# First two layers: heads of three attention branches between chunks of projections and of gate-and-branch units

## The diff under test

The heads no longer run alone. The stick-breaking branch comes first: its projections lead, and its heads run between the nine chunks of the other projections. The sinks branch runs beside units 2 and 3, the causal branch beside units 0 and 1, a head's step after each half chunk (`next(filler)`). Units 4 and 5 follow alone. A softmax branch has two score banks, one bank for turned probabilities and one for outputs; units beside it use banks 4 to 7. The gate rows move from `probs` to the arena, the gate biases are loaded in three parts, and the chunks are laid out in the new order.

```diff
+    def softmax_beside(self, parts_of, v_of, ident, filler):
+
+
+        self.scores(0, parts_of(0))
+        self.scores(1, parts_of(1))
+        next(filler)
+        self.scores(0, parts_of(2))
+        self.scores(1, parts_of(3))
+        next(filler)
+        next(filler)
+        self.turn_probs(0, 2, ident)
+        next(filler)
+        for h in range(1, 8):
+            self.weigh(h - 1, v_of(h - 1), 2, (3, 3))
+            self.turn_probs(h % 4, 2, ident)
+            if h in (1, 3):
+                self.scores(0, parts_of(h + 3))
+                self.scores(1, parts_of(h + 4))
+            next(filler)
+        self.weigh(7, v_of(7), 2, (3, 3))
+        next(filler)
...
-A_QKV = [
...
+STICK_IN = [
+    ("turned", QB, 5), ("turned", QB + 2, 6), ("turned", KB, 7), ("turned", KB + 2, 5), ("rows", P, (6, 7))]
+QA0, QA1, KVA, QC0, QC1, KC0, KC1 = SOFTMAX_IN = [
+    ("turned", QA, 5), ("turned", QA + 2, 6), ("k and v", KA, 5),
+    ("turned", QC, 7), ("turned", QC + 2, 6), ("turned", KC, 5), ("turned", KC + 2, 7)]
+ROTATED_IN = dict(zip((QA, QA + 2, KA, QC, QC + 2, KC, KC + 2), (7, 6, 5, 7, 6, 5, 5)))
+VC = ("rows", P + 512, (6, 7))
+BIASES = {1: 5, 0: 0, 2: 13}
+GATE_ROWS, NORM_FINAL_ROW = 9, 17
...
-        hT = (m.hT_hi, m.hT_lo)
-        oT = (m.oT_hi, m.oT_lo)
 
         self.stay_warm()
         self.eng.wait_ge(m.nat_ready, w.next(m.nat_ready, 2))
         self.turn_rows(m.nat, (0, 1, 2, 3), ident)
         self.coming = {0, 2, 4, 6}
-
...
+        for job in STICK_IN:
+            self.inputs(job)
+        self.eng.wait_ge(m.copied, w.next(m.copied, 4))
+        self.stick_beside_inputs(rot)
 
         self.eng.wait_ge(m.roped, w.next(m.roped, 3))
-        self.softmax_heads(
+        self.softmax_beside(
             lambda h: [(a_tile(m, QA + h % 4)[(h // 4) * DH:(h // 4 + 1) * DH, :],
                         a_tile(m, KA)[(h // 4) * DH:(h // 4 + 1) * DH, :])],
-            lambda h: [a_v(m, t, (h // 4) * DH, (h // 4 + 1) * DH) for t in range(TT)], ident)
...
+            lambda h: [a_v(m, t, (h // 4) * DH, (h // 4 + 1) * DH) for t in range(TT)], ident,
+            itertools.chain(self.unit(2), self.unit(3)))
         self.eng.wait_ge(m.roped, w.next(m.roped, 4))
         self.eng.wait_ge(m.copied, w.next(m.copied, 2))
-        self.softmax_heads(
+        self.softmax_beside(
             lambda h: [(a_tile(m, QC + h // 2)[(h % 2) * DH:(h % 2 + 1) * DH, :],
                         a_tile(m, KC + h // 2)[(h % 2) * DH:(h % 2 + 1) * DH, :])],
-            lambda h: [a_v(m, t, P + 512 + h * DH, P + 512 + (h + 1) * DH) for t in range(TT)], ident)
-
-
+            lambda h: [a_v(m, t, P + 512 + h * DH, P + 512 + (h + 1) * DH) for t in range(TT)], ident,
+            itertools.chain(self.unit(0), self.unit(1)))
         self.eng.wait_ge(m.oT_ready, w.next(m.oT_ready))
-        for u in range(6):
...
+        for u, base in ((4, 0), (5, 4)):
+            for _ in self.unit(u, base):
+                pass
...
+        for h in range(4):
+            logits(h)
+        self.inputs(QA0)
+        self.inputs(QA1)
+        rotation(QA0)
+        self.inputs(KVA)
+        rotation(QA1)
+        for h in range(4):
+            sums(h)
+        self.inputs(QC0)
+        rotation(KVA)
+        self.eng.wait_ge(m.copied, self.w.next(m.copied, 2))
+        out(0)
+        out(1)
+        logits(4)
+        logits(5)
+        self.inputs(QC1)
+        rotation(QC0)
+        out(2)
+        out(3)
+        logits(6)
+        logits(7)
+        self.inputs(KC0)
+        rotation(QC1)
+        self.inputs(KC1)
+        rotation(KC0)
+        for h in range(4, 8):
+            sums(h)
+        self.inputs(VC)
+        rotation(KC1)
+        for h in range(4, 8):
+            out(h)
+
+    def unit(self, u, base=4):
+
+
+        m = self.m
+        gates = [self.bank(base), self.bank(base + 1)]
+        for half in range(2):
+            c = self.chunk()
+            for part in range(2):
+                last = self.rows(gates, c, 512, (m.hT_hi, m.hT_lo), 4, 4 * half, KT, ks=(2 * part, 2 * part + 2))
+                if part:
+                    self.used(last)
+                yield
+        outs = [self.bank(base + 2), self.bank(base + 3)]
+        branch = tuple(a[:, 4 * (u // 2):4 * (u // 2) + 4, :] for a in (m.oT_hi, m.oT_lo))
+        c = self.chunk()
+        for part in range(2):
+            last = self.rows(outs, c, 512, branch, 4, 0, 4, ks=(2 * part, 2 * part + 2))
+            if part:
+                self.used(last)
+            yield
...
+        self.settle()
+        self.eng.wait_ge(m.probs_free, self.w.next(m.probs_free))
+        for h in range(4):
+            magnitude(h)
+        self.split(1)
+        exps()
+        self.inputs_out(QA0)
+        self.split(1)
+        logs()
+        self.inputs_out(QA1)
+        self.split(1)
+        self.inputs_out(KVA)
+        self.split(1)
+        weights(0)
+        weights(1)
+        self.inputs_out(QC0)
+        self.split(1)
+        magnitude(4)
+        magnitude(5)
+        self.oT_high(1, tile0, (4, 4))
+        weights(2)
+        weights(3)
+        self.inputs_out(QC1)
+        self.split(1)
+        magnitude(6)
+        magnitude(7)
+        self.oT_high(3, tile0, (4, 4))
+        exps()
+        self.inputs_out(KC0)
+        self.split(1)
+        logs()
+        self.inputs_out(KC1)
+        self.split(2)
+        weights(4)
+        weights(5)
+        self.inputs_out(VC)
+        self.oT_high(5, tile0, (4, 4))
+        weights(6)
+        weights(7)
+        self.oT_high(7, tile0, (4, 4))
+
+    def softmax_beside(self, tile0, sinks=False):
+
+        self.split(1)
+        self.exp_pair(0, sinks)
+        self.exp_pair(1, sinks)
+        self.split(1)
+        self.probs_out(0, 2)
+        self.probs_out(1, 2)
+        self.gates()
+        self.split(1)
+        self.probs_out(2, 2)
+        self.oT_high(1, tile0, (3, 3))
+        self.exp_pair(2, sinks)
+        self.probs_out(3, 2)
+        self.split(1)
+        self.probs_out(4, 2)
+        self.oT_high(3, tile0, (3, 3))
+        self.exp_pair(3, sinks)
+        self.probs_out(5, 2)
+        self.split(1)
+        self.probs_out(6, 2)
+        self.oT_high(5, tile0, (3, 3))
+        self.probs_out(7, 2)
+        self.gates()
+        self.split(1)
+        self.oT_high(7, tile0, (3, 3))
...
 def gate_rows(m, t):
-    return m.probs[:, :, :].rearrange("p a b -> p (a b)")[:, t * 512:(t + 1) * 512]
+    return a_tile(m, GATE_ROWS + 2 * t, 2)
...
+        self.isa.memset(m.small[:, 11:12], 0.0).then_inc(m.probs_free, 1)
+        self.split(2)
+        magnitudes()
+        rope(QA0)
+        self.split(1)
+        log_weights()
+        rope(QA1)
+        self.split(1)
+        rope(KVA)
+        self.split(1)
+        self.oT_low(0, tile0, (4, 4))
+        rope(QC0)
+        self.split(1)
+        self.oT_low(1, tile0, (4, 4))
+        rope(QC1)
+        self.split(1)
+        magnitudes()
+        rope(KC0)
+        self.split(1)
+        log_weights()
+        self.split(1)
+        rope(KC1)
+        self.oT_low(2, tile0, (4, 4))
+        self.oT_low(3, tile0, (4, 4))
+
+    def softmax_beside(self, tile0, mask, sink, units, before):
+
+        self.subtrahends(0, mask, SCALE, sink, 2)
+        if before is not None:
+            self.weigh_rows(before)
+        self.split(1)
+        self.subtrahends(1, mask, SCALE, sink, 2)
+        self.divided(0, sink)
+        self.split(1)
+        self.divided(1, sink)
+        self.subtrahends(2, mask, SCALE, sink, 2)
+        self.gate_in(units[0], 4, 16)
+        self.split(1)
+        self.oT_low(0, tile0, (3, 3))
+        self.divided(2, sink)
+        self.subtrahends(3, mask, SCALE, sink, 2)
+        self.weigh_rows(units[0])
+        self.split(1)
+        self.oT_low(1, tile0, (3, 3))
+        self.divided(3, sink)
+        self.split(1)
+        self.oT_low(2, tile0, (3, 3))
+        self.gate_in(units[1])
+        self.split(1)
+        self.oT_low(3, tile0, (3, 3))
+
+    def gate_in(self, u, base=4, rows=0):
+
+        m = self.m
+        at = BIASES[u // 2] * S + 512 * (u % 2)
+        bias = m.arena[:, at:at + 512]
+        self.settle()
+        if rows:
+            self.eng.wait_ge(m.rows_loaded, self.w.next(m.rows_loaded, rows))
+        self.eng.wait_ge(m.w_used, self.w.product_done())
+        for t in range(TT):
+            self.isa.tensor_tensor(gate_rows(m, t), m.bank[base + t][:], bias, ALU.add).then_inc(m.gate_in, 1)
+            self.eng.drain().then_inc(m.free[base + t], 1)
+
+    def weigh_rows(self, u, base=4):
+
+        m = self.m
+        half = u % 2
+        self.eng.wait_ge(m.w_used, self.w.product_done())
+        for t in range(TT):
+            self.eng.wait_ge(m.gate_out, self.w.next(m.gate_out))
+            out = m.nat[:, t, 512 * half:512 * half + 512]
+            dst = out if u // 2 == 1 else gate_rows(m, t)
+            self.isa.tensor_tensor(dst, gate_rows(m, t), m.bank[base + 2 + t][:], ALU.mult) \
```

(244 more changed lines are left out.)

92 lines of the change are left out of this document (23 added, 69 removed).

## The program it belongs to

```python
def hybrid_layer(x, ...):                       # run twice
    h = rmsnorm(x, norm_mix)
    qa, ka, va, qb, kb, vb, qc, kc, vc, gates = split(h @ w_in)
    o_a = swa_sink_attention(rope(qa), rope(ka), va, sinks)   # 8 heads, 2 kv heads, band of 128, softmax
    o_b = stick_breaking_attention(qb, kb, vb)                # 8 heads, log-sigmoid and a running sum
    o_c = moba_attention(rope(qc), rope(kc), vc)              # 8 heads; at 256 tokens causal softmax
    g = sigmoid(gates.reshape(B, S, 3, D) + b_gate.reshape(3, D))
    merged = g[:, :, 0] * (o_a @ w_branch[0]) + g[:, :, 1] * (o_b @ w_branch[1]) + g[:, :, 2] * (o_c @ w_branch[2])
    x = x + merged @ w_out
    h = rmsnorm(x, norm_ffn)
    u_a, u_v = split(causal_depthwise_conv(h @ w_up))
    return x + (silu(u_a) * u_v) @ w_down
```

## The kernel as it stood

| | |
|---|---|
| time, median of 3 runs | 2707.37 us (2696.85 to 2708.14) |
| profiled execution, span | 2697.0 us |
| TensorE busy | 2569.2 us, 95% |
| VectorE busy | 1873.7 us, 69% |
| ScalarE busy | 1443.7 us, 54% |
| GpSimd busy | 36.6 us, 1% |
| mean granted TensorE clock | 0.959 |

### One profiled run, no edit

How to read it: one execution, slowest core, us unless ns; L and a number is a source line. 1 busy time by engine, 2 the same in 40 slices (tenths; PEclk the granted TensorE clock), 3 DMA queues, 4 the chain that set the end, 5 groups by cost and what they waited for, 6 DMA issues and landing times.

```text
span 2697.0 us, 38879 instructions
## 1 busy us (share of the span) xinstructions
PE 2569.2 (95%) x13770; PEld 2161.1 (80%) x13770; DVE 1873.7 (69%) x2141; ACT 1443.7 (54%) x1434; POOL 36.6 (1%) x46
## 2 busy tenths in 40 slices
PE   8979999998899999999999988999999999999997
PEld 7758799896688998868998767878787878788785
DVE  4536688745466876745445647888888888888888
ACT  4454444444544443533433434767677777776764
POOL 0010000000000000000000000000000000000000
PEclk9989999998899999979999788999999999999999
DMA  6305545441254554423553225989898989898986
GB/s 255 141 20 199 187 174 186 155 168 67 100 197 157 188 186 162 153 78 135 184 184 137 94 78 202 369 313 375 316 368 323 348 324 356 328 345 335 341 336 261
DMA packets 81898, 595.27 MB, mean 221 GB/s; under 512 B 9088, under 2 KB 9232, under 8 KB 10256
## 3 DMA queue, kind: packets, MB, share of 16 engines
q1 hardware_dynamic: 80624, 583.64, 58.3%
q0 software_dynamic: 1184, 10.45, 1.0%
HBM read 593.01 MB, written 1.05 MB: 220 GB/s over the span
## 4 chain that ended last, share of the span: by engine, by line
issue 69%; PE 24%; DVE 3%; DVEq 1%; ACT 1%; POOL 1%; DMA 0%; ACTq 0%; POOLq 0%
PE bank L291 6%; PE bank L292 6%; PE bank L293 6%; PE bank L377 2%; DVEq L571 1%; DVE w_lo L579 1%; PE bank L402 1%; PE bank L387 1%; DVE probs L642 0%; ACT w_hi L459 0%; DVE x_tok L1741 0%; POOL probs L738 0%; PE bank L403 0%; PE bank L337 0%; POOL small L730 0%
## 5 line engine op out<-in xcount | busy, mean ns | idle before, releaser
L579 DVE TENSOR_TENSOR w_lo<-raw,w_hi 128x2048 fp32r<-128x2048 f32 x550 | 1249.4, 2290 | 431.6 <-ACT w_hi L459 391.9
L459 ACT CAST w_hi<-raw 128x2048 fp32r<-128x2048 f32 x550 | 1050.4, 1913 | 506.9 <-PE bank L293 494.3
L291 PE MATMUL bank<-w_hi,hT_hi 128*128 128x512 f32 (+3 forms) x1360 | 538.1, 396 | 19.1 <-DVE w_lo L579 12.5
L293 PE MATMUL bank<-w_hi,hT_lo 128*128 128x512 f32 (+3 forms) x1360 | 526.1, 387 | 0.0
L292 PE MATMUL bank<-w_lo,hT_hi 128*128 128x512 f32 (+3 forms) x1360 | 525.6, 386 | 0.0
L291 PE MATMUL bank<-hT_hi,w_hi 128*128 128x256 f32 (+1 forms) x1568 | 451.1, 288 | 5.1 <-DVEq L597 4.5
L293 PE MATMUL bank<-hT_hi,w_lo 128*128 128x256 f32 (+1 forms) x1568 | 445.1, 284 | 0.0
L292 PE MATMUL bank<-hT_lo,w_hi 128*128 128x256 f32 (+1 forms) x1568 | 445.1, 284 | 0.0
L291 PE MATMUL bank<-w_hi,oT_hi 128*128 128x512 f32 x876 | 343.2, 392 | 6.7 <-DVE oT_lo L1077 3.6
L292 PE MATMUL bank<-w_lo,oT_hi 128*128 128x512 f32 x876 | 342.2, 391 | 0.0
L293 PE MATMUL bank<-w_hi,oT_lo 128*128 128x512 f32 x876 | 341.7, 390 | 0.0
(11 more groups left out here) (263 smaller groups left out, 1931.5 us busy)
## 6 DMA issues: line engine op xcount, KB each, us to landing
raw<-in_weights_dram SPq DMA_DIRECT2D x554, 1024.0 KB, 5.5
arena<-in_norms_dram POOLq DMA_DIRECT2D x2, 2048.0 KB, 8.1
arena<-in_b_gate_dram POOLq DMA_DIRECT2D x2, 1536.0 KB, 7.0
tables<-in_tables_b_dram POOLq DMA_DIRECT2D x1, 1216.0 KB, 6.2
x_tok<-in_x_dram SPq DMA_DIRECT2D x1, 1024.0 KB, 5.1
arena<-in_norm_final_dram POOLq DMA_DIRECT2D x2, 512.0 KB, 7.7
out_dram<-x_tok SPq DMA_DIRECT2D x2, 512.0 KB, 2.6
tables<-in_tables_a_dram POOLq DMA_DIRECT2D x1, 768.0 KB, 9.8
```

What stands on the lines that cost most here:

```text
L291: mm(out, st[0], mv[0], start=start, stop=False, skip_group_check=True)
L293: return mm(out, st[1], mv[0], start=False, stop=stop, skip_group_check=True)
L459: self.isa.copy(m.w_hi[:, slot, :], m.raw[:, raw, :]).then_inc(m.hi_ready, 1)
L579: self.isa.tensor_tensor(m.w_lo[:, slot, :], m.raw[:, raw, :], m.w_hi[:, slot, :].bitcast(F32), ALU.subtract).then_inc(m.lo_ready, 1)
```

## Measured

The kernel now needs 1.4% less time.

The changed kernel takes 2662.98 us (median of 4 runs, 2655.51 to 2665.68) against 2702.11 us before (4 runs): ratio 0.9856, 95% interval 0.9834 to 0.9878, or 39 us less. Its profiled execution spans 2663.9 us, against 2697.0 us.

The account below looks back on a forecast made before the run. Projections and units were taken as bound by TensorE, attention by the chain of engines within a head. At most 62 us saved less 24 us lost gave 38 us gained: 2669 us, range 2645 to 2696.

Parts of the forecast that it names:

- While heads run alone TensorE is starved and slow: In the 81 us of a layer's 24 heads: TensorE busy 62.1 and 61.1 us at clock 0.79 and 0.83.
- The attention's own work is 49 to 51 us a layer, so that at most 62 us can be saved: At clock 1.00 attention costs 49 and 51 us against 81: at most 32 and 30 us saved, 62 in all.
- the second layer's stretch: Layer two's attention, taken as 81 us with TensorE busy 61.1 us at clock 0.83: at most 30 us saved.
- The waits for GpSimd and VectorE go: First layer's attention: TensorE's waits on GpSimd and VectorE, 12.4 and 3.9 us, are part of the saving.
- 3 to 5 us are lost again in each branch, 12 us a layer: Heads beside chunks: fixed order of VectorE and ScalarE costs 3 to 5 us per branch, 12 us per layer.
- 38 us forecast: Whole kernel: at most 62 us saved less 24 us lost again, 38 us gained.
- two dangers: Stick-breaking: second group has only two projection chunks to hide exp, log, mask and sums; last heads wait for a copy behind V.
- VectorE has enough time beside the units, 33 us of work in 50: A softmax branch with six chunks: VectorE needs some 33 us, TensorE some 50 us.
- The strongest way to be slower: each of 48 heads waits a whole lo split: Fixed order makes 48 heads wait 2.3 us each, 110 us against 62 gained: 2755 us; slower given 0.05.

## Afterwards

### Why the prediction came true in its total, and not in its parts

The main cause of the gain of 39 us: the eight stick-breaking heads of each layer no longer run alone. With them alone between the projection chunks the kernel took 2658.3 us, with the softmax branches alone beside the units it took 2698.8 us, against 2663.0 us for the whole change and 2702 us before. Putting the sixteen softmax heads of a layer beside the units earned nothing.

- *While heads run alone TensorE is starved and slow.* Right. In layer one the 17.0 us gained are 8.0 us less idle and 9.0 us less busy time for the same matmuls, at a granted clock of 0.97 instead of 0.94.
- *The attention's own work is 49 to 51 us a layer, so that at most 62 us can be saved.* It held as a bound, but the second layer's stretch was read 13 us too late, from 643 to 724 us. Its attention runs from 629.7 to 711.5 us: by its three branches 49 us of work in 81.8 us, so 32.5 us and not 30 were to be had there. In layer one the work at full clock is 22.3 x 0.73 + 18.4 x 0.84 = 32 us for the softmax branches, which took 47 us, and 22.0 x 0.81 = 18 us for stick-breaking, which took 35 us: 15 and 17 us to be had.
- *The waits for GpSimd and VectorE go.* Right: from 12.4 and 3.9 us to 0.3 us and none. In their place TensorE waits 6.4 us for the attention's one output bank, and 4.0 us and not 1.2 for the end of attention.
- *3 to 5 us are lost again in each branch, 12 us a layer.* This is the step that failed, though the sum came close: 38 us forecast, 39 us measured. That closeness is luck: I had stick-breaking lose too much and the softmax branches too little, and the two errors nearly cancel. The loss in layer one was 32.5 - 17.0 = 15.5 us, in layer two 32.5 - 19.5 = 13.0, and it did not spread. Stick-breaking, for which I named two dangers (two chunks to hide its second group, a copy behind V), lost 0.7 us of its 17.3 and kept 16.6. The two softmax branches, for which I took 6 to 10 us together, lost 14.8 us of 15.2: 8.7 us of waits, 4.7 for the output bank and 4.0 for the end of attention, and 6.1 us in which TensorE was busy beyond the 132.2 us that branches and units take at full clock. Layer two repeats it: 19.1 us less with stick-breaking, 0.4 us less with the softmax branches. Two projection chunks of 6 us each hid exp, log, mask and sums but for 0.3 us.
- *VectorE has enough time beside the units, 33 us of work in 50.* True by share (89 us busy in the 148.5 us of softmax branches and units) and of no help. TensorE's program ran into VectorE's order twice. The output's low part, 0.4 us of work that frees the one output bank, stood behind VectorE's lo split of a weight chunk, 2.3 us, which itself waited for ScalarE's hi split behind a sigmoid: with the low part ahead of the split the kernel took 2653.9 us. And TensorE waited 4.0 us for the end of attention before two gate chunks that do not read it: with that wait before the product that does, 2651.7 us. With both, 2639.8 us. So about 23 us of what the softmax branches were to bring lay in these two places. With both edits their loss in layer one is 6.0 us: 2.0 us of waits for the bank and 4.0 us of low clock, by the trace; no run removed these.
- *The strongest way to be slower: each of 48 heads waits a whole lo split.* It did happen, at a few heads and not at 48: three waits for the output bank in layer one, 2.9 us the longest.

The clock made the longer waits dearer. In layer one of the changed kernel the granted clock was 1.00 from 133 us until TensorE's wait of 2.94 us for the output bank in the causal branch, a wait of 1.76 us among it; the stretch behind it, then the next, by the view of stretches:

```profile
210.00:217.00 7.00, 6.53 (x22) 4.29 (x23) 3.51 (x19) 3.85 (x10) 0.00 (x0) 0.52 0.48 153
217.00:230.00 13.00, 13.00 (x63) 9.51 (x62) 8.73 (x13) 5.56 (x14) 0.00 (x0) 1.00 0.27 86
```

For 7 us it was at its lower level, 1.2 GHz, and back at 2.4 GHz after them. The Trainium skill, "TensorE: Matmul & The Clock Gate", Part 1, puts it so: "the default state is throttled, and activity releases the throttle"; the trace agrees for this wait, and not for the slow stretch without a wait in the last section. By this trace such a wait costs its own length and half of the slow stretch behind it: with the wait of 4.0 us moved, TensorE was idle 4.1 us less in layer one and busy 2.6 us less.

A table load stands ahead of the first sigmoid of a softmax branch in ScalarE's program, 1.28 us at 149.52 us, and was no part of the bank's wait. The Trainium skill, "ScalarE: Activation LUTs", "What ACT_TABLE_LOAD costs", gives about 1283 ns for a load; the trace agrees. It lay within ScalarE's wait for the gate rows that VectorE writes, which ended 2.46 us after the load.

### What to carry to other kernels

When work that starves an engine is laid between work that feeds it, expect the gain where the slack between dependent steps is whole chunks (here two of 6 us), and count it branch by branch. Where the slack was half a chunk of 3 us, busy shares said nothing: write down the fixed order of each helper engine, and put the short step that frees a scarce buffer ahead of the long one that only runs ahead. A wait for a whole stage belongs before the first instruction that reads its result.

### What the runs showed of the hardware

The granted clock fell not only after waits. In the kernel before it was at half from 119.7 to 130 us, in the sinks branch. TensorE's last wait ahead of it was 0.33 us at 118.5 us, and within it TensorE was busy 9.92 of 10 us:

```profile
120.00:130.00 10.00, 9.92 (x31) 6.29 (x32) 7.52 (x46) 5.67 (x23) 0.00 (x0) 0.50 0.01 2
```

From 115.5 to 124.2 us it carried nothing but the scores of heads, float32 products with 64 rows of weights, then the turning and weighing of probabilities. In layer one of the changed kernel the same score products, between halves of chunks, ran at 1.00 (132.95 to 200 us), behind a wait of 1.70 us for the output bank and with one of 1.76 us among them.

That is no rule for laying scores between chunks. In layer two of the same execution, at the same place of the program and behind the same wait of 1.70 us, the clock was at half for 3.3 us:

```profile
629.80:633.10 3.30, 3.30 (x8) 2.15 (x7) 2.78 (x14) 2.07 (x6) 0.15 (x1) 0.50 0.52 161
```

With both edits it was at half at that place in layer one, from 133.4 to 138.6 us and beyond. The same work with the same wait met either level, so a difference of 2 to 3 us in a layer can be the clock's alone. What decides between them no run here shows.
